# Building the second half of the power table on GpSimd, a quarter at a time

**Profile.** One profiled execution on the slowest core, in us unless ns is written; L12 is line 12 of the kernel. 1 busy time (PEld: TensorE's weight loads), 2 busy tenths in 40 slices (PEclk: granted clock), 3 DMA queues, 4 the chain that ended last, 5 costly groups with the idle time before them and its releaser, 6 DMA issues.

```text
span 722.9 us, 7485 instructions; the slowest of 8 cores (719.7 to 722.9 us)
## 1 busy us (share of the span) xinstructions
PE 596.9 (83%) x3029; PEld 271.2 (38%) x3029; DVE 200.6 (28%) x421; ACT 107.6 (15%) x196; POOL 22.6 (3%) x35
## 2 busy tenths in 40 slices
PE   9999999999969378999997788766776767677675
PEld 7888856544434122333242222222222222222221
DVE  4997510499999711010100000000000000000002
ACT  5544441143121010010110000000000000001000
POOL 0000002023010000000000000000000000000000
PEclk9999999999989789888788778998889899989999
DMA  7999999999999999999999999999999999999994
GB/s 220 289 294 347 342 310 329 341 341 342 342 327 301 328 325 338 343 343 340 342 341 340 336 342 341 347 334 339 335 345 347 335 345 336 346 334 345 336 343 143
DMA packets 44753, 236.63 MB, mean 327 GB/s; under 512 B 6416, under 2 KB 15760, under 8 KB 17968
## 3 DMA queue, kind: packets, MB, share of 16 engines
q1 hardware_dynamic: 43648, 233.85, 96.1%
q10 hardware_dynamic: 864, 1.72, 0.8%
q0 software_dynamic: 208, 0.59, 0.4%
HBM read 235.56 MB, written 0.52 MB: 327 GB/s over the span
## 4 chain that ended last, share of the span: by engine, by line
DMA 48%; PE 36%; DVE 13%; issue 1%; SPq 1%; ACT 1%; DVEq 0%; ACTq 0%
PE acc L1003 20%; DMA ring<-w_d 19%; DMA ring<-w_U 13%; DMA ring<-w_G 13%; PE side L982 5%; DVE tmp L148 3%; PE turn L982 3%; PE acc L982 3%; DVE own L149 2%; DMA w_raw<-w_u 2%; DVE own L151 2%; DMA bias<-bias_p 2%; PE turn L1235 1%; DVE power L337 1%; DVE b_tmp L338 1%
## 5 line engine op out<-in xcount | busy, mean ns | idle before, releaser
L1003 PE MATMUL acc<-ring,xg 128*64 128x512 f32 x1024 | 269.7, 678 | 49.6 <-DMA ring<-w_U 49.1
L1003 PEld LDWEIGHTS acc<-ring,xg 128*64 128x64 f32 x1024 | 84.0, 153 | 214.2 <-issue 213.2
L1003 PE MATMUL acc<-ring,m_t 128*64 128x512 f32 x352 | 92.0, 669 | 38.9 <-DMA ring<-w_d 37.4
L951 DVE SCALAR_TENSOR_TENSOR s_c<-s_b,turn 128x256 f32<-128x256 f32 x11 | 4.6, 421 | 230.4 <-ACT s_b L642 230.4
L1003 PEld LDWEIGHTS acc<-ring,m_t 128*64 128x64 f32 x352 | 30.9, 151 | 97.9 <-issue 96.2
L1003 PE MATMUL acc<-ring,mrg 128*64 128x512 f32 x128 | 33.1, 683 | 1.5 <-DVE mrg L941 1.5
L545 ACT ACTIVATE g_sb<-acc,col 128x512 f32<-128x512 f32 x11 | 7.6, 689 | 154.6 <-PE acc L1003 152.9
L697 DVE TENSOR_TENSOR w_low<-w_raw,wk_hi 128x1024 fp32r<-128x1024 f32 x16 | 19.6, 1225 | 19.0 <-ACT wk_hi L495 16.3
L982 PE MATMUL side<-wk_hi,xk_hi 128*128 128x512 f32 x64 | 20.3, 393 | 0.2 <-ACT wk_hi L495 0.2
L982 PE MATMUL side<-w_low,xk_hi 128*128 128x512 f32 x64 | 20.1, 391 | 0.1
L982 PE MATMUL side<-wk_hi,x_low 128*128 128x512 f32 x64 | 20.0, 389 | 0.0
(11 more groups left out here) (225 smaller groups left out, 533.6 us busy)
## 6 DMA issues: line engine op xcount, KB each, us to landing
ring<-w_G SPq DMA_DIRECT2D x44, 1024.0 KB, 9.1
ring<-w_U SPq DMA_DIRECT2D x44, 1024.0 KB, 9.2
ring<-w_d SPq DMA_DIRECT2D x42, 1024.0 KB, 9.3
ring<-w_g SPq DMA_DIRECT2D x32, 1024.0 KB, 13.7
ring<-w_o SPq DMA_DIRECT2D x16, 1024.0 KB, 9.2
ring<-w_q SPq DMA_DIRECT2D x8, 1024.0 KB, 19.5
ring<-w_b SPq DMA_DIRECT2D x8, 1024.0 KB, 16.7
ring<-w_a SPq DMA_DIRECT2D x8, 1024.0 KB, 9.1
```

What stands on the lines that cost most here:

```text
L1003: ins = mm(acc[nb % 2][rows, :], still[job[0]][:, k, :], k_tiles(ring[PLACE[u]], NB)[:, j, :], start=k == 0, stop=k == kt - 1)
```

**Timings so far.**

| what | value |
| --- | --- |
| median of 3 runs | 730.73 us |
| profiled execution, its own time | 724.75 us |
| its span on the slowest core | 722.9 us |
| TensorE busy | 596.9 us (83%) |
| VectorE busy | 200.6 us (28%) |
| ScalarE busy | 107.6 us (15%) |
| GpSimd busy | 22.6 us (3%) |
| HBM read | 235.56 MB |
| HBM rate over the span | 327 GB/s |

**Task.**

```python
def s5_mixer(u, lam_re, lam_im, log_dt, b_re, b_im, c_re, c_im, d_skip, w_glu, b_glu):
    ...
    x_re = jnp.einsum('gpc,blgc->blgp', bb_re, ug)
    x_im = jnp.einsum('gpc,blgc->blgp', bb_im, ug)
    ...
    _, _, h_re, h_im = lax.associative_scan(combine, (ar, ai, x_re, x_im), axis=1)
    y = (jnp.einsum('gcp,blgp->blgc', c_re, h_re)
         - jnp.einsum('gcp,blgp->blgc', c_im, h_im)
         + d_skip * ug).reshape(bsz, seq, SSM_WIDTH)
    z = jax.nn.gelu(y)
    return z * jax.nn.sigmoid(z @ w_glu + b_glu)
```

**Modification.** The step `power1` of VectorE is gone. GpSimd makes the second half of the table instead, four groups (a quarter) at a time, each as soon as TensorE has turned the quarter of the first half that lies in its place, with a scratch tile of its own; `tab4` to `tab7` each wait for their quarter. The masked copies move from GpSimd to VectorE, and `bu0` to `bu3` move ahead of `g1:0-1`.

```diff
--- before.py
+++ after.py
@@ -64,8 +64,8 @@
 FFN = DFF // NB
 
 ORDER = ["q0:0-1", "q0:1-4", "u_turn", "kv", "tab0", "g0:0-1", "turn q0", "past0", "tab1", "g0:1-2", "past1", "tab2", "g0:2-3", "past2", "tab3",
-         "g0:3-4", "past3", "b_turn", "power1", "g1:0-1", "turn g0", "bu0", "bu1", "g1:1-2", "bu2", "bu3",
-         "g1:2-3", "bu4", "bu5", "scan0 1-4", "g1:3-4", "bu6", "bu7", "spread1", "scan0 4-8", "join0", "g2:0-1", "turn g1",
+         "b_turn", "g0:3-4", "past3", "bu0", "bu1", "bu2", "bu3", "g1:0-1", "turn g0", "scan0 1-4", "g1:1-2", "bu4", "bu5",
+         "scan0 4-8", "g1:2-3", "bu6", "bu7", "spread1", "g1:3-4", "join0", "g2:0-1", "turn g1",
          "tab4", "g2:1-2", "past4", "tab5", "entry0", "g2:2-3", "past5", "tab6", "fix0 0-2", "g2:3-4", "past6", "tab7", "bias",
          "fix0 2-4", "g3:0-1", "turn g2", "past7", "g3:1-2", "scores", "exps", "fix0 4-8", "g3:2-4", "probs", "scan1 1-4",
          "skip", "values", "yb", "scan1 4-8", "b0:0-1", "turn g3", "join1", "y0", "entry1", "b0:1-2", "fix1 0-4", "b1:0-1",
@@ -207,13 +207,13 @@
 
         u_past = [at("u_past0", [P, QT, NB], 144.5), at("u_past1", [P, QT, NB], 174.5)]
         u_own = at("u_own", [P, 2, GP, GC], 152.5)
-        b_tmp = at("b_tmp", [P, 1024], 152.5)
         a_dup = at("a_dup", [P, 2, 9, 2, 2 * HP], 156.5)
         q_t = at("q_t", [P, PAIRS, TOK], 161)
         k_dup = at("k_dup", [P, 2, KEYS], 163)
         v_c = at("v_c", [P, KEYS], 164)
         g_sb = [at(f"g_sb{i}", [P, NB], 164.5 + 2 * i) for i in range(2)]
         tmp = at("tmp", [P, 2 * TOK * MO], 168.5)
+        p_pool = at("p_pool", [P, 256], 170.5)
         order = at("order", [P, P], 173.5)
         b_t = at("b_t", [P, HT, 2, NS], 190.5)
         u_turned = at("u_turned", [P, HT, TOK], 204.5)
@@ -302,7 +302,7 @@
         glu_tanh, ya_ready, mrg_ready, xown_here, xg2_ready = (sem("glu_tanh"), sem("ya_ready"), sem("mrg_ready"),
                                                                sem("xown_here"), sem("xg2_ready"))
         ff_tanh, out_ready, out_st = sem("ff_tanh"), sem("out_ready"), sem("out_st")
-        dve_own = sem("dve_own")
+        dve_own, pool_own = sem("dve_own"), sem("pool_own")
 
         def arrived(u):
 
@@ -420,6 +420,7 @@
         @block.gpsimd
         def _(pool):
             v = nc.gpsimd
+            mine = Chain(pool, pool_own)
             v.memset(ones[:, :], 1.0).then_inc(ones_ready, 1)
             pool.wait_ge(k_done, KT - 1)
             for h in range(2):
@@ -446,19 +447,21 @@
                     pool.dma_start(k_dup[0:64, 1, :], k_dup[64:P, 1, :]).then_inc(k_here, 16)
                     pool.wait_ge(power_ready, 1)
                     spread(0)
-                elif step.startswith("bu"):
+                    pool.wait_ge(dup_ready, 8)
+                elif step in ("tab0", "tab1", "tab2", "tab3"):
 
                     ct = int(step[-1])
-                    if ct == 0:
-                        pool.wait_ge(ut_ready, 1)
-                        pool.wait_ge(mask_ready, 1)
-                    elif ct >= 2:
-                        pool.wait_ge(bu_done, ct - 1)
-                    v.tensor_tensor(u_bd[ct % 2][:, :, :], u_turned[:, ct:ct + 1, :].to_broadcast([P, GT, TOK]),
-                                    mask[:, :].unsqueeze(2).to_broadcast([P, GT, TOK]), ALU.mult).then_inc(bd_ready, 1)
+                    g0, g1 = GT * ct, GT * ct + GT
+                    pool.wait_ge(tab_done, 2 * ct + 2)
+                    mine(v.tensor_copy(power[:, g0:g1, :, POS - 2], lam[:, 8:10, HP + g0:HP + g1].rearrange("p r g -> p g r")))
+                    for n in (1, 2, 4, 8, 16, 32):
+                        double(v, mine, p_pool, n, g0, g1)
+                    double(v, mine, p_pool, 64, g0, g0 + 2)
+                    double(v, mine, p_pool, 64, g0 + 2, g1)
+                    v.memset(col[:, 1:2], 0.0).then_inc(power_ready, 1)
                 elif step == "spread1":
 
-                    pool.wait_ge(power_ready, 2)
+                    pool.wait_ge(power_ready, 5)
                     spread(1)
                 elif step == "skip":
                     pool.wait_ge(c_here, 16)
@@ -740,6 +743,11 @@
                 v.tensor_scalar(u_past[n][:, j, :], u_past[n][:, j, :], rs[:, P + j:P + j + 1], None, ALU.mult
                                 ).then_inc(u_scaled, 1)
 
+            def own_rows(ct):
+
+                v.tensor_tensor(u_bd[ct % 2][:, :, :], u_turned[:, ct:ct + 1, :].to_broadcast([P, GT, TOK]),
+                                mask[:, :].unsqueeze(2).to_broadcast([P, GT, TOK]), ALU.mult).then_inc(bd_ready, 1)
+
             def turned_block(job):
 
                 nb = BLOCK[job]
@@ -777,17 +785,21 @@
                     v.tensor_reduce(past[:, gs, :, :].rearrange("p g r k -> p (g r k)"),
                                     prods[:, :, :, :, :].rearrange("p g q w c -> p (g q) (w c)"), AX.X, ALU.add
                                     ).then_inc(past_ready, 1)
-                elif step == "power1":
-
-                    dve.wait_ge(tab_done, 8)
-                    dve.wait_ge(dup_ready, 8)
-                    dve.wait_ge(ut_done, 1)
-                    mine(v.tensor_copy(power[:, :, :, POS - 2], lam[:, 8:10, HP:].rearrange("p r g -> p g r")))
-                    for n in (1, 2, 4, 8, 16, 32):
-                        double(v, mine, b_tmp, n, 0, HP)
-                    for g0 in (0, HP // 2):
-                        double(v, mine, b_tmp, 64, g0, g0 + HP // 2)
-                    v.tensor_copy(col[:, 1:2], vecs[:, 0:1]).then_inc(power_ready, 1)
+                elif step == "b_turn":
+
+                    dve.wait_ge(ut_ready, 1)
+                    dve.wait_ge(mask_ready, 1)
+                    for ct in range(2):
+                        own_rows(ct)
+                elif step.startswith("bu"):
+
+                    ct = int(step[-1])
+                    if ct < 4:
+                        dve.wait_ge(bu_done, ct + 1)
+                        own_rows(ct + 2)
+                    elif ct >= 6:
+                        dve.wait_ge(bu_done, ct - 1)
+                        own_rows(ct)
                 elif step.startswith("join"):
 
                     h = int(step[-1])
@@ -1130,7 +1142,7 @@
                     ins.then_inc(bu_done, 1)
                 elif step.startswith("tab"):
                     ct = int(step[-1])
-                    pe.wait_ge(power_ready, 1 + ct // 4)
+                    pe.wait_ge(power_ready, max(1, ct - 2))
                     for i in range(2):
                         out_ = take(1 + i, tab_ready, 2 * ct + i + 1)
                         for g in range(2):
```

**Estimate beforehand.** From 146 to 248 us the bias transfer was taken to gate VectorE's scores, with freed slots limiting the weight stream: 730.7, less about 1 (earlier start), plus about 3 (late bias), gives 732.5 us, range 728.3 to 740.5.

**Effect.** The edit hardly moved the run time (+0.49%).

The change made the kernel slower: 734.36 us against 730.42 us before (medians of 20 executions each), a ratio of 1.0049 with a 95% interval of 1.0032 to 1.0067. All ratios here leave out executions with one die over 1% longer at a lower clock and those over 1.5% above the fastest of their kernel, which is 1 of 20 before and 3 of 20 after, so this one gives +3.6 us where the medians differ by 3.9 us.

A forecast was written before the change was run, and what follows sets the result against it.

The forecast's parts named there:

- VectorE's saved 19.4 us: Second half of the power table, 146.41 to 165.88 us: removing it starts the second half's output at best about 1.2 us sooner.
- The first scan, join, entry and fix: VectorE between 146 and 248 us: without the table work these steps come some 10 to 16 us earlier.
- A quarter: GpSimd's 33 table operations for four groups, starting at about 127 us: estimated 13 us undisturbed, 17 us contended.
- GpSimd ends at 183 to 200 us: Four quarters end between 179 and 195 us, the spread 4 to 5 us later; bias, issued at 191.4, waits for it.
- "+3 us" of the sum: Bias issue late by some 2 to 3 us in the middle case, also holding ScalarE and TensorE's gate block; most stays.
- the limit of the weight stream: Between 146 and 248 us the weight stream was said to be limited by freed slots, so most of a delay stays.
- forecast of about +2 us: Whole kernel: 730.7 us, less about 1, plus about 3, gives 732.5 us; chance of slower 0.42.
- The other way it could go: GpSimd ends ahead of 190 us, earlier VectorE work smooths slot release: 728.5 us; chance of faster 0.25.

**Why the prediction was right in its range and wrong in its cause.**

**The main cause.** The change cost 3.6 us (ratio 1.0049) because of the new order of the steps. The weights stream through a ring of 1 MB slots, and a slot can be filled again once TensorE has used it. Four own products (`bu0` to `bu3`, which multiply the masked copies) now stand together ahead of the first weight products of `g1`, and TensorE frees no slot for 9.7 us where it was 5.5 to 6.5 us. The weight stream, at 341 GB/s with the DMA engines fully busy before, falls to 296 and 301 GB/s from 150 to 190 us in two traces. Nothing makes that up: from 190 to 700 us the rate was 339 GB/s before and 337 and 339 after.

The runs show it from both sides. In the kernel before, the order alone cost a factor of 1.0025 (1.0004 to 1.0045), took the longest gap to 9.0 us and the rate to 321 GB/s; with the order put back and all the rest of the change kept, the kernel took 0.9995 (0.9969 to 1.0021) of the time of before in one series and 1.0043 (1.0006 to 1.008) in another, which had three executions of 735 us among ones of 727 (the kernel before had four of 736 to 738 us among 29 there, and the medians agree within 0.1%), and the traced one of them had a low clock on two cores; with the new order kept and GpSimd's arithmetic taken out it still took 1.0057 (1.004 to 1.0073). That the gap is what does it shows in one more variant, with only two of the four products ahead: the gap there was 6.4 us and the rate from 150 to 160 us 335 GB/s, against 293 with four ahead and 343 before.

**Step by step.**
- *VectorE's saved 19.4 us are worth at most 1.2 us, as the bias transfer sets the start of the scores.* Right. With the old order and the second table made by no engine at all, the ratio was 1.0004 (0.9989 to 1.0019).
- *The first scan, join, entry and fix come 10 to 16 us earlier.* Half right. On core 6 the scan came 14.8 us and the join 12.9 us earlier (152.04 and 165.86 us), but entry and fix only 0.8 and 0.5 us (182.85 and 190.74 us). They stand behind past steps, for which VectorE has to wait for TensorE.
- *A quarter takes GpSimd 13 us undisturbed and 17 us beside VectorE.* Right: 12.4 to 13.4 and 17.6 us.
- *So GpSimd ends at 183 to 200 us, in the middle late by 2 to 3 us, and holds up the bias.* This step failed. VectorE is mostly idle once its table work is gone, so only one quarter of four was contended, and the spread took 3.5 us where 4 to 5 were estimated. The spread ended at 185.6 us on core 6, at the early end of the range and 6.9 us ahead of the bias issue at 192.42 us, which was at 192.44 us before. The "+3 us" of the sum came from a delay that did not exist.
- *The order of the steps.* The prediction had no term for it. It named free slots as the limit of the weight stream and did not count when TensorE would free them with the products moved. (Before the change the DMA engines were fully busy from 150 to 190 us, at 341 GB/s, so slots had not yet become the limit.) The order alone measured 1.8 us (0.3 to 3.3), the whole change 3.6 and 4.9 us in two series. The forecast of about +2 us is half of the first of these and came from another cause; that 732.5 us lies near 734.36 us is luck.
- *The other way it could go: GpSimd ends ahead of 190 us, an early VectorE smooths slot release, and the stream gains a few us.* GpSimd did end ahead of 190 us, but release became more uneven, and the stream lost.

**What comes on top of the order.** An estimate from the rates, 40 us x (1 - rate/341.3), on cores at a clock of 1.00, is 2.4 us for the order alone and 3.2 us with the masked copies on VectorE as well (313.7 GB/s, six cores of the variant without GpSimd's table arithmetic). There the copies stand behind other work in VectorE's queue: the second pair of own products waits 1.21 us instead of 0.38 us, and the last pair up to 1.22 us for copies that are queued behind the scan. The variant that moved two own products back shows what such a wait can do: it grew to 6.87 us, the stream fell to 86 GB/s for 10 us, and the kernel took 1.014 (1.0101 to 1.0179). The split of the rest is not settled, since the intervals of the order alone (up to 1.0045) and of the change without table arithmetic (from 1.004) overlap.

**The clock.** Where the granted clock falls to 0.81 before 180 us, the loss grows. One block of 16 weight products, which frees 2 MB, takes 6.64 us with its neighbours at 0.81 and 5.54 us at 1.00, and 2 MB at 341 GB/s take about 6.1 us. So at 1.00 TensorE frees slots faster than they are filled, and at 0.81 slower. In one execution of the change with its order undone, two cores with 0.81 before 130 us had spans of 732 to 734 us, the six others 719 to 725 us. In the two traces of the changed kernel six and four of eight cores fell that early, in the one of before none; but two fell in a kernel without GpSimd's arithmetic, and none in a second trace of a kernel with it. What brings an early fall about, and whether the change makes it more frequent, stays open.

**What to carry to other kernels.**

When a stream through a ring is the limit, count for every reordering when the consumer frees its slots: here a longer gap between two releases cost time although the amount of work was the same, and what was lost stayed lost. Spread work that frees nothing thinly between work that does. Before taking load off an engine, look at which wait ends last behind it; an engine that is over 90% busy for 90 us can still give back nothing. And a small producer step (here a masked copy of 0.43 us) should not be queued behind a long chain on the engine it moves to.

**What the runs showed of the hardware.**

- GpSimd and VectorE slow each other. A 128x256 product on GpSimd took 0.62 us alone and 0.68 to 1.06 us beside the scan, and the scan's 128x512 products went from 0.69 us to as much as 0.99 us (core 0 of the changed kernel). The Trainium skill, "Trainium Architecture — The Big Picture", section "What this means for kernel authors", has DVE and GpSimd share a port pair under an exclusive lock; these rows agree that they contend.
- A 128x256 product took GpSimd 0.62 us where a masked copy of that size took VectorE 0.43 us, 1.4 times as long. The Trainium skill, "GPSIMD Engine Reference", section "Elementwise — side-by-side cycle accounting", gives 1.96 times for an add of 2048 elements. At the size here the measurement is lower, and it decides.
- The granted clock went from 1.00 to 0.81 of the 2.4 GHz level, on cores 0 and 1 of the changed kernel after a stretch in which TensorE was busy throughout, and a block of 16 weight products from 3.65 to 4.43 us. The Trainium skill, "TensorE: Matmul & The Clock Gate", section "Seeing it yourself", tells of a limiter for peak current at 13/16 of the clock, which agrees with the 0.81. It puts that on a whole die; here the falls came by pairs of cores, in one trace at about 133 us on cores 0 and 1, at 172 us on 2 and 3, at 155 us on 4 and 5, and not before 200 us on 6 and 7. Where the two differ, the measurement decides.
